# Decay and key rate side by side in the array's row halves, a new order of the RWKV stage, and earlier loads for the merge

**Trace summary.** One profiled execution on the slowest core, in us unless ns is written; L12 is line 12 of the kernel. 1 busy time (PEld: TensorE's weight loads), 2 busy tenths in 40 slices (PEclk: granted clock), 3 DMA queues, 4 the chain that ended last, 5 costly groups with the idle time before them and its releaser, 6 DMA issues.

```text
span 2398.6 us, 64316 instructions; the slowest of 8 cores (2371.1 to 2398.6 us)
## 1 busy us (share of the span) xinstructions
PE 2078.3 (87%) x22995; PEld 1195.4 (50%) x23179; DVE 1282.9 (53%) x2132; ACT 983.2 (41%) x2257; POOL 636.4 (27%) x804
## 2 busy tenths in 40 slices
PE   2798999887388999989999997659999799999998
PEld 1455554443135666556666665425444455555443
DVE  3575665887346777768877875414434322222222
ACT  5465665665135655545555654211222221111111
POOL 0344223434122443544434442200101011111000
PEclk9999999998678999989999997669999899999999
DMA  9823414431300001341000001291333255544132
GB/s 232 194 95 111 109 42 78 119 111 46 90 5 24 26 10 37 36 64 31 22 27 15 20 10 35 64 177 44 123 112 74 80 84 60 60 54 53 62 106 88
DMA packets 152178, 169.69 MB, mean 71 GB/s; under 512 B 74524, under 2 KB 120220, under 8 KB 151232
## 3 DMA queue, kind: packets, MB, share of 16 engines
q1 hardware_dynamic: 66848, 122.27, 16.2%
q0 software_dynamic: 85024, 43.29, 14.7%
HBM read 157.95 MB, written 50.88 MB: 87 GB/s over the span
## 4 chain that ended last, share of the span: by engine, by line
PE 65%; DVE 13%; issue 9%; ACT 5%; DMA 3%; POOL 2%; POOLq 2%; DVEq 1%; SPq 1%; ACTq 0%
PE ps L1256 26%; PE ps L2675 13%; PE ps L2540 8%; PE ps L2690 7%; PE ps L477 4%; DVE t_nr L750 3%; PE ps L2531 3%; POOLq L162 2%; POOL t_kb L707 1%; DMA t_Axst<-x 1%; ACT t_Pq L639 1%; DVE t_t2k L736 1%; DVE t_oq L787 1%; PE ps L2315 1%; DVE t_t1k L735 1%
## 5 line engine op out<-in xcount | busy, mean ns | idle before, releaser
L1256 PE MATMUL ps<-t_hc,t_Wr 128*128 128x512 bf16 (+1 forms) x804 | 200.9, 395 | 35.8 <-DMA t_g2b<-g 22.4
L2784 DVE TENSOR_TENSOR t_actT<-t_sgl,ps 128x410 bf16<-128x410 f32 (+1 forms) x110 | 64.1, 582 | 240.8 <-PE ps L2675 240.8
L477 PE MATMUL ps<-t_W,t_hT 128*128 128x512 bf16 x736 | 180.4, 394 | 12.0 <-issue 5.2
L2675 PE MATMUL ps<-t_hF,t_WG 128*128 128x410 bf16 (+1 forms) x880 | 171.0, 336 | 0.0
L2675 PE MATMUL ps<-t_hF,t_WU 128*128 128x410 bf16 (+1 forms) x880 | 170.9, 336 | 0.0
L639 ACT ACTIVATE t_Pq<-ps,t_nm 128x256 bf16<-128x256 f32 (+1 forms) x384 | 158.9, 442 | 22.8 <-DVE t_mx L758 15.2
L2690 PE MATMUL ps<-t_Wd,t_actT 128*128 128x512 bf16 (+1 forms) x733 | 160.7, 379 | 0.9 <-issue 0.2
L2729 ACT ACTIVATE t_sgl<-ps 128x410 f32<-128x410 f32 (+1 forms) x110 | 56.5, 513 | 246.5 <-PE ps L2675 246.5
L648 ACT COPY t_Pk<-ps 128x1024 bf16<-128x1024 bf16 (+1 forms) x96 | 82.5, 860 | 177.2 <-PE ps L526 177.2
L1256 PEld LDWEIGHTS ps<-t_hc,t_Wr 128*128 128x128 bf16 (+1 forms) x864 | 79.3, 101 | 123.0 <-issue 45.2
L2540 PE MATMUL ps<-t_hc,t_Wg 128*128 128x512 bf16 x502 | 119.4, 390 | 18.3 <-POOLq L162 17.3
(11 more groups left out here) (364 smaller groups left out, 4480.9 us busy)
## 6 DMA issues: line engine op xcount, KB each, us to landing
t_hc<-hT_scr SPq DMA_DIRECT2D x12, 1024.0 KB, 6.6
kv_p<-t_kv SPq DMA_DIRECT2D x21, 512.0 KB, 2.9
num_scr<-t_nr SPq DMA_DIRECT2D x32, 264.0 KB, 3.1
t_nr<-num_scr SPq DMA_DIRECT2D x16, 528.0 KB, 3.7
t_Axst<-x SPq DMA_DIRECT2D x16, 512.0 KB, 10.6
t_Rx<-x SPq DMA_DIRECT2D x16, 512.0 KB, 4.6
x_scr<-t_Rx SPq DMA_DIRECT2D x16, 512.0 KB, 2.9
t_Yx<-x_scr SPq DMA_DIRECT2D x16, 512.0 KB, 5.3
```

Source lines behind the costliest of these rows:

```text
L477: ins = pe.matmul(pb[M1_ if j == 1 else M0_], lhsT=hT[:, kc, tok0:tok0 + d * 127 + 1:d], rhs=W3[k % 2][j][:, kc, :], start=(kc == 0), stop ...
L1256: return pe.matmul(out, lhsT=lhsT, rhs=rhs, start=start, stop=stop, skip_group_check=True)
L2675: ins = pe.matmul(pb[2 * (i % 2) + j][:, 0:n_], lhsT=W[f % 2][:, kc, :], rhs=hF[:, kc, hc0:hc0 + n_], start=(kc == 0), stop=(kc == 7), ski ...
```

**Starting point.**

| quantity | value |
|---|---|
| three timed runs, us | 2398.35, 2520.36 (median), 2527.12 |
| profiled execution, us | 2400.57 |
| span of the profiled core (core 6), us | 2398.6 |
| spans of all cores, us | 2371.1 to 2398.6 |
| mean granted TensorE clock of the cores | 0.930 to 0.941 |
| TensorE busy (share of the span) | 2078.3 us (87%) |
| VectorE, ScalarE, GpSimd busy | 53%, 41%, 27% |
| last outputs' store (`obT_scr`), issue to landing, median of four from 1500 to 1610 us | 4.5 us |
| chain that ended last, TensorE's share | 65%, of it line 1256 (RWKV's matmuls) 26% |

**Task.**

```python
def rwkv7_time_mix(p, prev, wkv0, lw):
    pf = p.astype(jnp.float32)
    shifted = jnp.concatenate([prev.astype(jnp.float32)[:, None], pf[:, :-1]], axis=1)
    xm = pf + (shifted - pf) * lw['mu_shift']
    r, k, v, xw, xa, xg = split_cols(xm, [B_WIDTH] * 3 + [DECAY_LORA, AAA_LORA, GATE_LORA])   # 64, 64, 160
    log_w = -jax.nn.softplus(-(lw['w0'] + jnp.tanh(xw) @ lw['w2'])) - 0.5    # decay
    decay = jnp.exp(-jnp.exp(log_w))
    a = jax.nn.sigmoid(lw['a0'] + xa @ lw['a2'])                              # key rate
    gate = jax.nn.sigmoid(xg) @ lw['g2']
    kk = heads(k * lw['k_k'])
    kk = kk / jnp.maximum(jnp.sqrt(jnp.sum(kk * kk, axis=-1, keepdims=True)), 1e-12)
    k = k * (1.0 + (a - 1.0) * lw['k_a'])
    ...
    def step(S, inp):
        r_t, w_t, k_t, v_t, kk_t, a_t = inp
        sa = jnp.einsum('bhij,bhj->bhi', S, -kk_t)
        S = (S * w_t[:, :, None, :] + sa[..., None] * (kk_t * a_t)[:, :, None, :]
             + v_t[..., None] * k_t[:, :, None, :])
        return S, jnp.einsum('bhij,bhj->bhi', S, r_t)
    S_last, ys = lax.scan(step, wkv0.astype(jnp.float32), xs)
    ...
    out = (yn + bonus.reshape(Bn, T, B_WIDTH)) * gate

# hybrid_mixer, after attention (o_a) and RWKV (o_b)
y_a = o_a @ lw['w_proj_a']
y_b = o_b @ lw['w_proj_b']
merged = jax.nn.sigmoid(gate_a) * y_a + jax.nn.sigmoid(gate_b) * y_b
out = merged @ lw['w_out']
```

**Change tried.** The matmuls of `decay` and `rate` become neighbours in TensorE's stream; `decay` also waits for the unit's mixed values (`mv`). The loops of TensorE, ScalarE, VectorE and GpSimd get a new order, with some calls moved over the edge of a pass (t against t-1). The wait for the second group of constants (`d_dc2`: `cen`, `gnc`, `g2a`, `g2b`) moves from ahead of the loops to the first output. GpSimd issues the merge's weights (`Wpa`, `Wpb`, `Wg`) inside its loop, at t = 34 to 37, instead of after it.

```diff
@@ -1144,43 +1144,48 @@
                 y_ = yt[c % 8][:].rearrange("p (h i) -> p h i", h=8)
                 p.tensor_tensor(out=y_, in0=y_, in1=yv[c % 2][:].unsqueeze(2).broadcast_to([128, 8, 64]), op=ALU.mult).then_inc(*DG.by("scl", c))
 
+            def merge_weights(q):
+                if not 0 <= q < 4:
+                    return
+                if q == 0:
+                    for k_ in ("Pr", "Pk", "Pv", "praw", "ss", "D2"):
+                        p.wait_ge(*DP.to(k_, NU - 1))
+                    for k_ in ("A", "Bf", "rk"):
+                        p.wait_ge(*DV.to(k_, NU - 1))
+                    for k_ in ("R", "KT", "svr", "svk", "svv"):
+                        p.wait_ge(*DG.to(k_, NU - 1))
+                    p.wait_ge(*DA.to("kk2", NU - 1))
+                cols = slice(q % 2 * 512, (q % 2 + 1) * 512)
+                if q < 2:
+                    p.dma_start(out=Wpa[:, :, cols], in_=w_pa_d.rearrange("(kc p) c -> p kc c", p=128)[:, :, cols]).then_inc(d_e1, 16)
+                    p.dma_start(out=Wpb[:, :, cols], in_=w_pb_d.rearrange("(kc p) c -> p kc c", p=128)[:, :, cols]).then_inc(d_e1, 16)
+                p.dma_start(out=Wg[:, :, q * 512:(q + 1) * 512], in_=w_in_v[:, :, A_COLS + SH + q * 512:A_COLS + SH + (q + 1) * 512]).then_inc(d_e1, 16)
+
             p.memset(pwc[:, 0:1], 64e-5).then_inc(*DG.by("eps"))
             p.memset(pwc[:, 1:2], -0.5).then_inc(*DG.by("minus_half"))
             p.wait_ge(*DG.to("minus_half"))
             for t in range(-8, NU + 16):
-                root_y(t - 8)
-                scale_y(t - 8)
-                key_rows(t - 2)
+                merge_weights(t - NU - 2)
+                r_rows(t - 2)
+                save_low(t - 1, 1)
+                restore_low(t, 2)
+                kept_state(t - 7)
+                save_r(t - 1)
+                k_rows(t - 2)
                 restore_v(t - 1)
-                save_low(t - 1, 1)
-                restore_low(t - 1, 0)
-                save_low(t - 1, 0)
-                r_rows(t - 2)
-                save_low(t - 2, 2)
-                restore_low(t, 2)
-                restore_k(t - 1)
                 save_v(t - 2)
-                save_r(t - 1)
-                kept_state(t - 7)
-                k_rows(t - 2)
+                first_W(t - 5)
+                save_low(t - 1, 2)
+                restore_r(t)
+                root_y(t - 7)
+                scale_y(t - 7)
+                restore_low(t, 0)
+                restore_k(t)
+                key_rows(t - 1)
+                save_k(t - 1)
                 restore_low(t, 1)
-                save_k(t - 1)
-                first_W(t - 5)
-                restore_r(t)
-
-            for k_ in ("Pr", "Pk", "Pv", "praw", "ss", "D2"):
-                p.wait_ge(*DP.to(k_, NU - 1))
-            for k_ in ("A", "Bf", "rk"):
-                p.wait_ge(*DV.to(k_, NU - 1))
-            for k_ in ("R", "KT", "svr", "svk", "svv"):
-                p.wait_ge(*DG.to(k_, NU - 1))
-            p.wait_ge(*DA.to("kk2", NU - 1))
-            for q in range(2):
-                cols = slice(q * 512, (q + 1) * 512)
-                p.dma_start(out=Wpa[:, :, cols], in_=w_pa_d.rearrange("(kc p) c -> p kc c", p=128)[:, :, cols]).then_inc(d_e1, 16)
-                p.dma_start(out=Wpb[:, :, cols], in_=w_pb_d.rearrange("(kc p) c -> p kc c", p=128)[:, :, cols]).then_inc(d_e1, 16)
-            for q in range(4):
-                p.dma_start(out=Wg[:, :, q * 512:(q + 1) * 512], in_=w_in_v[:, :, A_COLS + SH + q * 512:A_COLS + SH + (q + 1) * 512]).then_inc(d_e1, 16)
+                save_low(t, 0)
+
             for i in range(4):
@@ -1240,7 +1245,7 @@
                     s.wait_ge(*DV.to("wkvp", c))
                     h0 = c // 16 * 8
                     s.dma_start(out=wkv_p_d[h0:h0 + 8].rearrange("h i j -> i h j"), in_=wst[0:64, :].rearrange("p (h j) -> p h j", h=8)).then_inc(d_wkvp, 16)
-                o = t - 1 - 10
+                o = t - 1 - 9
                 if 0 <= o < NU:
                     oh, on, oa, _ = unit(o)
                     s.wait_ge(*DV.to("ob", o))
@@ -1275,12 +1280,12 @@
                     return
                 chunk_ready(e)
                 if k == 0:
+                    if low(e, 1):
+                        pe.wait_ge(*DV.to("ml", e))
                     if e >= 1:
                         pe.wait_ge(*DV.to("A", e - 1))
                     pass
                 if k == 1:
-                    if low(e, 0):
-                        pe.wait_ge(*DV.to("ml", e))
                     if e >= 1:
                         pe.wait_ge(*DV.to("A", e - 1))
                     pass
@@ -1308,9 +1313,9 @@
                 if not 0 <= e < NU:
                     return
                 chunk_ready(e)
+                if low(e, 0):
+                    pe.wait_ge(*DV.to("ml", e))
                 if low(e, 1):
-                    pe.wait_ge(*DV.to("ml", e))
-                if low(e, 0):
                     pe.wait_ge(*DV.to("ml", e))
                 if e >= 1:
                     pe.wait_ge(*DV.to("A", e - 1))
@@ -1353,6 +1358,7 @@
                     return
                 lora_ready(e)
                 pe.wait_ge(*DV.to("mk", e))
+                pe.wait_ge(*DV.to("mv", e))
                 mm(pb[E1][:, :], w2a2[0:64, lora_cols(e)], lw[0:64, :]).then_inc(*DP.by("dec", e))
 
             def rate(e):
@@ -1647,6 +1653,8 @@
                 if not 0 <= o < NU:
                     return
                 oh, on, oa, og = unit(o)
+                if o == 0:
+                    pe.wait_ge(d_dc2, 96)
                 if oa == 0:
                     if oh == 0:
                         pe.wait_ge(*DV.to("Sl", o + 1))
@@ -1660,14 +1668,29 @@
 
             pe.wait_ge(d_dc, 64)
             pe.wait_ge(d_dcp, 64)
-            pe.wait_ge(d_dc2, 96)
             for t in range(-8, NU + 16):
+                proj_k(t - 1)
+                gram_b(t - 5)
+                solve(t - 6, 0)
+                turn_state(t - 7)
+                proj_v(t - 1)
+                state(t - 6, 0)
+                step_NW(t - 5, 1)
+                step_L(t - 5, 1)
+                bonus(t - 10)
+                rhs(t - 6, 1)
                 last_tokens(t - 1)
+                gram_k(t - 5)
+                decay(t - 1)
+                rate(t - 1)
+                step_L(t - 5, 2)
+                step_NW(t - 5, 2)
+                solve(t - 6, 1)
                 turn_y(t - 10)
                 turn_v(t - 5)
                 turn_bk(t - 5)
+                state(t - 6, 1)
                 step_L(t - 5, 3)
-                state(t - 6, 1)
                 step_NW(t - 5, 3)
                 low_proj(t, 2)
                 gate(t - 10)
@@ -1675,32 +1698,16 @@
                 step_L(t - 5, 4)
                 step_NW(t - 5, 4)
                 outputs_a(t - 6)
+                norm_rows(t - 1)
                 rhs(t - 5, 0)
-                norm_rows(t - 1)
                 outputs_b(t - 6)
                 step_L(t - 5, 5)
                 step_NW(t - 5, 5)
+                low_proj(t, 1)
                 low_proj(t, 0)
-                low_proj(t, 1)
                 proj_r(t)
                 step_NW(t - 5, 6)
                 lower(t - 4)
-                proj_k(t)
-                gram_b(t - 4)
-                solve(t - 5, 0)
-                proj_v(t)
-                turn_state(t - 6)
-                step_L(t - 4, 1)
-                step_NW(t - 4, 1)
-                state(t - 5, 0)
-                decay(t)
-                gram_k(t - 4)
-                bonus(t - 9)
-                rhs(t - 5, 1)
-                rate(t)
-                step_L(t - 4, 2)
-                step_NW(t - 4, 2)
-                solve(t - 5, 1)
 
         def D_scalar(a):
```

ScalarE's and VectorE's loops are reordered too; of them, the part around decay and rate (calls in the order of one pass, unit or block as written):

```diff
@@ D_scalar @@
-                decay_tanh(t - 1)
-                low_tanh(t - 5, 2)
-                key_square(t - 1)
-                evac_Rh(t - 6, 1)
-                rate_tanh(t - 1)
+                evac_last(t - 1)
+                rate_tanh(t - 1)
+                decay_tanh(t - 1)
                 evac_N(t - 5, 2)
+                evac_Uu(t - 6, 1)
                 evac_L(t - 5, 2)
-                evac_Uu(t - 6, 1)
-                gamma_end(t - 1)
-                evac_last(t - 1)
                 evac_Vt(t - 5)
-                gamma(t - 1)
+                evac_BK(t - 5)
                 evac_N(t - 5, 3)
                 evac_L(t - 5, 3)
-                evac_BK(t - 5)
+                gamma(t - 1)
...
@@ D_vector @@
             v.wait_ge(d_dcp, 64)
-            v.wait_ge(d_dc2, 96)
...
+                key_scale(t)
+                evac_W(t - 4, 1)
+                norm_gain(t - 9)
+                state_sum(t - 5)
+                decay_sums(t)
+                evac_W(t - 4, 2)
+                next_state(t - 5)
+                gated(t - 9)
```

More of the change, by code:

```diff
@@ L1882, in D_scalar @@
             for t in range(-8, NU + 16):
[L1883 to L1887, removed]
+                evac_last(t - 1)
```

(51 more changed lines are left out.)

**Estimate beforehand.** TensorE's own instruction stream was taken to bound the RWKV stage's first two thirds, transfers its two ends. From 2400.6 us, 9 + 17 + 11 = 37 us less, rounded up for delays, gave 2364 us, range 2338 to 2396.

**Effect.** New time over old: 0.9909, so faster.

| | before | after |
|---|---|---|
| median of the timed runs, us | 2461.95 | 2377.46 |
| lowest, us | 2398.35 | 2374.74 |
| profiled execution, us | 2400.57 | 2378.16 |
| spans of the cores, us | 2371.1 to 2398.6 | 2353.9 to 2376.2 |

The ratio is 0.9909, with a 95% interval of 0.9892 to 0.9926: about 22 us of 2400. It is taken from runs in which no half of the chip was disturbed, which is why it is nearer to 1 than the ratio of the two medians.

The account below looks back on a forecast made before the run.

Parts of the forecast that it names:

- the third expected source: Stage's end, before the merge: weights issued ten steps earlier are there, the last store sets the end near 1589; 11 us less.
- The start: Start of the RWKV stage: TensorE no longer waits for the late constants and starts near 651; 9 us less.
- way to a slower kernel: RWKV units: decay starts some 2 us later, its followers come late, no overlap; 1 us per unit, 2412 us; slower 0.06.
- The pair: Middle of the RWKV stage: decay's second pass lies over the rate's first; about 0.52 us in 32 units, 17 us.
- The new order I take as neutral: The engines' loops: the changed order of calls was given no gain and no cost in the sum.
- may cost the tail 1 or 2 us: Tail of the RWKV stage: GpSimd's issuing of the merge's weights, 3.54 us for four, may cost 1 or 2 us.

**Why the prediction was off in size.**

**The main cause of the outcome.** The 22 us come, by the medians of the cores, from two places: TensorE's earlier start (9.5 us) and the stretch from the first decay product to the last rate product, "main", in which the two now run side by side (742.0 to 730.7 us, 11.3 less). The early loads of the merge's weights, the third expected source, bring nothing net: the changed kernel with those loads put back behind the loop had a ratio of 0.9915 against 0.9909. They end TensorE's wait ahead of the merge (18.1 to 4.6 us) and lengthen the tail of the RWKV stage, from the last rate product to the last gate matmul, by as much (153.8 to 167.9 us). And of the pair's 33 us of TensorE time only 11 arrive: the order of the four engines that makes the pair pay costs 9 us itself, and in that order the pair brings 20. The share of pair and order is the less certain one: the kernel before with only the loads and the constants' wait moved had 0.9935 (0.991 to 0.996), so by the ratios all the rest brings 6 us, and the two intervals overlap.

**The start: right.** The prediction said that TensorE would start 9 us earlier, once the constants of the first output were no longer awaited. The medians are 660.5 and 651.0 us. It named the new wait of decay for the mixed values ("starts some 2 us later") only in its way to a slower kernel and left it out of the sum; at the first decay it gives 2.2 us back.

**The pair: mechanism right, term mis-sized.** The prediction let only the second pass of decay lie over the first pass of the rate, 0.52 us in a unit, 17 us in all. The trace of the changed kernel has all four passes in 1.16 us where two took 1.12. By the starts of the matmuls (2.10 us of TensorE for both products before, 1.08 after) that saves 1.02 us in a unit. The Trainium skill says in "TensorEngine Tiling (Array Packing)", Key Properties, that different tiles can load weights and multiply in parallel; the four passes in 1.16 us agree. The raw gain is 33 us, twice what was put down. That error was covered by the next two.

**"The new order I take as neutral": one of two steps that failed.** The order is not neutral, and without it the pair is a loss. With the new order kept and decay set apart from rate the main stretch took 750.6 us against 742.0 before. With decay set beside rate in the old order the kernel took 2428.83 us, a ratio of 1.0111, and the main stretch grew from 742.0 to 767.3 us. Decay now came later, and ScalarE and VectorE, which take their calls strictly in turn, had its tanh and its sums ahead of evacuations that TensorE needs. With tanh and sums moved back but the exponentials left ahead of the evacuations, ScalarE stood 95.4 us for the sums on core 3 between 700 and 1390 us, and the ratio was 1.021. With the exponentials behind the evacuations of V, of B and K, and of the third powers it was 1.0021, and the stretch fell from 794.5 to 748.2 us. This is the prediction's own way to a slower kernel ("tanh, sums and exponential come late for the inverse's next step"), priced at 1 us in a unit. It is real: with the pair alone, idle time in the main stretch rose by 40 us (median of the cores, 48.5 to 88.7), over 1 us in a unit. The overlap of the halves, which that way had denied, is real too. The full new order avoids most of it; which of its other moves bring the last 17.5 us (748.2 to 730.7) was not taken apart.

**The clock: left out of the sum.** In the main stretch the time at the lower level (1.2 GHz) went from 80 us before to 87 with the new order and 99 with the pair in it, and to 118 and 160 in the two badly ordered kernels (medians of the cores; between 87 and 99 the cores overlap, 68 to 109 and 82 to 119 us). At two of these falls, read in the trace of the changed kernel, TensorE had just done the gate's and norm's fp32 matmuls and a run of small ones. An estimate of the main stretch adds up the pair's 33 us, the idle time and half of the time at the lower level, all against the kernel before:

| kernel | pair | idle | half of lower clock | sum | measured |
|---|---|---|---|---|---|
| pair alone, old order | -33 | +40 | +19 | +26 | +25 |
| tanh and sums moved | -33 | +49 | +40 | +56 | +52 |
| exponentials moved too | -33 | +26 | +13 | +6 | +6 |
| new order, decay apart | 0 | +12 | +3 | +15 | +9 |
| changed kernel | -33 | +14 | +9 | -10 | -11 |

So both count: idle time and clock take back what the pair gives. Between the last two rows the pair loses 6 of its 33 us to the clock and 2 to waits; some 5 us between 33 and the measured 20 are not assigned. That the clock costs what half its time says is an estimate, not a run. The Trainium skill, "TensorE: Matmul & The Clock Gate", What's actually happening, has the gate set by how busy the array has been recently. The trace agrees only in part. On core 3, from 700 to 1390 us, the granted clock was 0.95 with 40.9 us idle (before) and 0.88 with 84.1 (tanh and sums moved), but 0.94 with 75.6 (pair alone) and 0.93 with 58.1 (exponentials moved too): the amount of idle time alone does not set it.

**The early loads "may cost the tail 1 or 2 us": the other step that failed, and the larger one.** The prediction said 11 us less ahead of the merge, and did not put the cost in the tail into its sum. The handover gave 13.5, with the last store landed in 1.71 us on core 1 and not in 4.5, but the tail cost 11 to 14. With the loads alone in the old order the tail was 170.6 us, with them taken out of the new order 153.8, so it is the loads and not the order. Twelve transfers of other data, issued by SyncE, gave 162.9 us. So 9 of the 14 us follow from traffic beside TensorE's stream when GpSimd issues nothing. On core 3 it shows as a lower clock (0.69 with no such traffic, 0.67 with the other data, 0.63 with the weights) and as gaps without any visible wait (2.0, 5.0 and 8.4 us). The prediction saw only GpSimd's issuing time and not that the transfers run while TensorE still works. Why traffic does this stays open. A possible reason for such gaps: "Runtime: NRT & Kernel Launch", Terms, in the Trainium skill has each engine's instruction memory refilled in 16 KiB blocks. The profile agrees in the size: a queue of instructions moved 0.28 MB in 17 packets on core 3 from 1385 to 1500 us, about 16 KB each, beside 7.34 MB of weights. That these refills were late was not tried, and the trace does not suggest it: over the tail of core 3 the queue moved 18 packets at 0.8% of the engines' time with the weights beside it and 19 at 0.9% without them.

**The sum.** 9 + 17 + 11 was put down as 37. Measured were 9.5 - 2.2 at the start, 33 less 22 in the middle, 13.5 less 11.4 at the end and 0.5 behind it: 21. So the end fell short by 9 us, the middle by 6 and the start by 2. The middle came out no worse because two large errors (16 us too little for the pair, 22 us too little for what it brings with it) stood against each other, and with them the time's place in the range is in part luck.

**What to carry to other kernels.**

In a kernel whose engines take their calls in a fixed order, moving one matmul moves the whole chain behind it; look at what stands behind its first consumers in the other streams, and move those (here the tanh, the sums and the exponentials behind the evacuations) before the matmul is judged, since half of the fitting can be worse than none. A transfer that is issued earlier to end a wait is not free if another engine works at full pace meanwhile: price the stretch into which it moves. Two fp32 products with 64 rows each can stand side by side in the row halves at about the cost of one (here 1.16 us against 1.12).

**What the runs showed that was not expected.**

- The two passes of a lone decay product run wholly beside the two of the rate: four passes in 1.13 to 1.25 us at the higher clock, most in 1.13, where two took 1.12. TensorE need not finish the first product to begin the second in the other rows.
- With decay beside rate in the old order, moving three of ScalarE's calls changed the kernel by 2% (1.021 to 1.0021), with TensorE's stream untouched.
- The granted clock went from 0.94 to 0.88 over 690 us on core 3 by the order of ScalarE's and VectorE's calls alone (pair alone against tanh and sums moved), with only 8.5 us more of idle time (75.6 to 84.1). So a bad order of the other engines can cost more in clock than in waits: in the main stretch 42 us more were spent at the lower level (118 to 160, medians), up to 21 us by the estimate of half, against 8 us more idle (88.7 to 97.2).
- Bulk transfers beside a stream of small matmuls lengthened 154 us by 9 (other data, from SyncE) to 14 us (the weights, from GpSimd), mostly as a lower clock and in part as gaps that no semaphore explains.
